# Output projection and MLP as one stream of weight pieces over three token chunks

**Profiler page.** How to read it: one execution, slowest core, us unless ns; L and a number is a source line. 1 busy time by engine, 2 the same in 40 slices (tenths; PEclk the granted TensorE clock), 3 DMA queues, 4 the chain that set the end, 5 groups by cost and what they waited for, 6 DMA issues and landing times. The chain is left out here.

```text
span 3750.1 us, 51020 instructions
## 1 busy us (share of the span) xinstructions
PE 3355.3 (89%) x19708; PEld 2831.6 (76%) x19708; DVE 1512.4 (40%) x2881; ACT 1206.4 (32%) x2580; POOL 674.5 (18%) x471
## 2 busy tenths in 40 slices
PE   5799999897689999999667999998976999999996
PEld 3478667686689999999644776676866899999995
DVE  2666333364343333333426653333634333333334
ACT  3255333132432222222232553331424322222222
POOL 1400110022321111111214001000313211111112
PEclk8899999998889999999868999999987899999998
DMA  6000211142211111111240001110422111111112
GB/s 240 7 13 1 64 42 33 36 165 80 95 63 45 45 34 45 45 45 34 95 185 19 1 9 56 42 40 29 165 79 98 60 45 45 45 34 45 45 34 101
DMA packets 127960, 224.95 MB, mean 60 GB/s; under 512 B 14672, under 2 KB 91744, under 8 KB 127712
## 3 DMA queue, kind: packets, MB, share of 16 engines
q1 hardware_dynamic: 127648, 222.62, 17.7%
q10 hardware_dynamic: 144, 0.13, 0.0%
HBM read 202.43 MB, written 25.01 MB: 61 GB/s over the span
## 5 line engine op out<-in xcount | busy, mean ns | idle before, releaser
L2061 DVE TENSOR_TENSOR mix<-mix,ps 128x512 f32<-128x512 f32 x576 | 395.1, 687 | 344.4 <-PE ps L2017 344.4
L2003 PE MATMUL ps<-h_hi,w_up_hi 128*128 128x384 f32 x1536 | 516.1, 336 | 9.9 <-PEq L512 9.9
L2003 PE MATMUL ps<-h_hi,w_up_lo 128*128 128x384 f32 x1536 | 515.6, 336 | 0.0
L2003 PE MATMUL ps<-h_lo,w_up_hi 128*128 128x384 f32 x1536 | 515.5, 336 | 0.0
L2017 PE MATMUL ps<-w_down_hi,u_lo 128*128 128x512 f32 x1152 | 448.8, 390 | 0.0
L2017 PE MATMUL ps<-w_down_lo,u_hi 128*128 128x512 f32 x1152 | 448.7, 390 | 0.0
L2017 PE MATMUL ps<-w_down_hi,u_hi 128*128 128x512 f32 x1152 | 448.1, 389 | 0.0
L2055 DVE TENSOR_TENSOR u_lo<-square,u_hi 128x384 fp32r<-128x384 f32 x192 | 132.4, 690 | 723.8 <-ACT u_hi L2037 723.8
L2003 PEld LDWEIGHTS ps<-h_hi,w_up_hi 128*128 128x128 f32 x1536 | 290.2, 189 | 11.9 <-issue 10.7
L2003 PEld LDWEIGHTS ps<-h_lo,w_up_hi 128*128 128x128 f32 x1536 | 290.1, 189 | 1.2
L2003 PEld LDWEIGHTS ps<-h_hi,w_up_lo 128*128 128x128 f32 x1536 | 290.0, 189 | 0.0
(11 more groups left out here) (275 smaller groups left out, 5632.7 us busy)
## 6 DMA issues: line engine op xcount, KB each, us to landing
ring<-in_w_ada SPq DMA_DIRECT2D x64, 512.0 KB, 4.9
w_up_raw<-in_w_ffn_up SPq DMA_DIRECT2D x32, 1024.0 KB, 5.4
w_down_raw<-in_w_ffn_down SPq DMA_DIRECT2D x32, 1024.0 KB, 5.0
w_ada_ring<-in_w_ada SPq DMA_DIRECT2D x32, 512.0 KB, 14.9
ring<-in_w_in SPq DMA_DIRECT2D x18, 512.0 KB, 5.2
in_x<-out_y_sample SPq DMA_DIRECT2D x16, 512.0 KB, 13.7
ring<-in_w_in SPq DMA_DIRECT2D x8, 1024.0 KB, 7.3
mix_x<-out_y_sample SPq DMA_DIRECT2D x16, 512.0 KB, 5.3
```

The source lines that it names most:

```text
L2003: mm = pe.matmul(ps[:, j % 3, 0:384], a[:, k, m * P:(m + 1) * P], b[:, k, n * 384:(n + 1) * 384], start=(k == 0 and a is up_hi and b is hi ...
L2061: dve.tensor_tensor(y, y, ps[:, 3 + j % 5, :], ALU.add).then_inc(sem("m_added"), 1)
```

**Starting point.**

| what | before |
|---|---|
| median of 3 runs | 3753.7 us (3752.19 to 3754.15) |
| the profiled execution's own time / span | 3751.82 us / 3750.1 us |
| PE busy | 3355.3 us (89%) |
| DVE / ACT / POOL busy | 1512.4 / 1206.4 / 674.5 us |
| mean granted TensorE clock | 0.941 |
| DMA | 224.95 MB, mean 60 GB/s |

**Reference program.**

```python
D_MODEL = 1024; SEQ = 128; DEC_SEQ = 1024; DEPTH = 2; D_FF = 4 * D_MODEL; N_MOD = 6

def rms_norm(x, g):
    xf = x.astype(jnp.float32)
    y = xf * lax.rsqrt(jnp.mean(xf * xf, axis=-1, keepdims=True) + EPS)
    return (y * g.astype(jnp.float32)).astype(x.dtype)

def modulation(cond, w_ada, b_ada):
    return jnp.split(jax.nn.silu(cond) @ w_ada + b_ada, N_MOD, axis=-1)

def squared_relu_mlp(h, w_up, w_down):
    return jnp.square(jax.nn.relu(h @ w_up)) @ w_down

def trunk_layer(x, mods, mixer, g_pre_mix, g_post_mix, g_pre_ffn, g_post_ffn, w_up, w_down):
    sh1, sc1, gt1, sh2, sc2, gt2 = mods
    mix_out, extras = mixer(rms_norm(x, g_pre_mix) * (1 + sc1) + sh1)   # ends in concatenate(heads) @ w_out
    x = x + gt1 * rms_norm(mix_out, g_post_mix)
    h = rms_norm(x, g_pre_ffn) * (1 + sc2) + sh2
    x = x + gt2 * rms_norm(squared_relu_mlp(h, w_up, w_down), g_post_ffn)
    return x, extras
```

**Change tried.** The hardware loop over layers becomes two written-out layers. The copy of the inputs to the outputs at the start goes: layer 0 reads the given inputs. Output projection, residual with norm, MLP and residual become one section, `tail()`. It works on three chunks of three tiles. The weights come in pieces of 128 rows by 1,024 columns (4 KB per partition) through a ring of three slots, for each chunk anew: 24 pieces of w_out, then 192 of the MLP, up and down by turns. A piece is loaded, cast (ACT) and subtracted (POOL), two pieces ahead of TensorE. The sums of a chunk stay in six PSUM banks, and no longer pass through SBUF after each group. The residual, the norm and the transposes of a finished chunk are laid over the steps after it (`BEGIN[e]` and the following); in layer 0 the residual after the MLP also makes the next layer's modulated input. For that the scan of layer 0 computes six modulation vectors, the last two of layer 1, at three scan steps per vector and not four. The next layer's first input weights are loaded within the MLP.

```diff
-        with nc.Fori(0, DEPTH) as l:
+        for l in range(DEPTH):
...
-                sp.dma_start(O["y_sample"], I["x_sample"]).then_inc(residual_copied, 16)
-                sp.dma_start(O["y_prompt"], I["x_prompt"]).then_inc(residual_copied, 16)
...
-                    mods = Modulation("mlp_mods", (3, 4, 2, 5),
+                    vectors = ((l, 2), (l, 5), (l, 3), (l, 4)) + (((l + 1, 0), (l + 1, 1)) if l + 1 < DEPTH else ())
+                    mods = Modulation("mlp_mods", vectors,
...
-                        v, q = divmod(i, 4)
-                        return range(v * KD + 3 * q, v * KD + min(3 * q + 3, KD)) if v < mods.n and q < 3 else ()
+                        v, q = divmod(i, 3)
+                        cuts_ = (0, 0, 4, 8) if v - 1 in mods.columns else (0, 3, 6, 8)
+                        return range(v * KD + cuts_[q], v * KD + cuts_[q + 1]) if v < mods.n else ()
...
+            def tail():
+                NG = D_FF // HID
+                GROUPS = 3 * NG
+                N_PIECES = 3 * KD + 4 * GROUPS
+                CW = 3 * P
...
+                BEGIN = [out_piece(n, KD - 1) + 1 for n in range(3)] + [down_piece(NG * (n + 1) - 1, 1) + 1 for n in range(3)]
+                STEPS = BEGIN[5] + 12
...
+                            def load_piece(i):
+                                slot = raw[:, i % 3, :]
+                                loaded = sem(f"piece_loaded{i % 3}")
+                                if i >= 3:
+                                    sp.wait_ge(sem("piece_lo"), i - 2)
...
+                            for i in range(N_PIECES):
+                                load_piece(i)
+                                if i == 2:
+                                    for u in range(3):
+                                        load_x(u)
+                                for u in at_step(i, 6):
+                                    store_x(u)
+                                for u in at_step(i, 8):
+                                    if u < 6:
+                                        load_x(u + 3)
+                                for u in at_step(i, -9):
+                                    if u >= 9:
+                                        load_x(u)
...
+                            def out(n, k):
+                                s = out_piece(n, k)
+                                pe.wait_ge(sem("piece_lo"), s + 1)
+                                for b in range(6):
...
+                                    pe.matmul(ps[:, b, :], a, w_hi[:, s % 3, cc], start=(k == 0), stop=False)
+                                    pe.matmul(ps[:, b, :], a, w_lo[:, s % 3, cc], start=False, stop=False)
+                                    mm = pe.matmul(ps[:, b, :], a_lo, w_hi[:, s % 3, cc], start=False, stop=(k == KD - 1))
+                                mm.then_inc(sem("piece_done"), 1)
+                                rounds(s)
...
+                            up(0, 0)
+                            up(0, 1)
+                            for j in range(GROUPS):
+                                for k in range(2):
+                                    down(j, k)
+                                    if j + 1 < GROUPS:
+                                        up(j + 1, k)
+                            for s in range(N_PIECES, STEPS):
+                                rounds(s)
...
+                            def piece_high(i):
+                                act.wait_ge(sem(f"piece_loaded{i % 3}"), 16 * loads_before(i))
+                                if i >= 3:
+                                    act.wait_ge(sem("piece_done"), i - 2)
+                                act.copy(w_hi[:, i % 3, :], raw[:, i % 3, :]).then_inc(sem("piece_hi"), 1)
...
+                            def piece_low(i):
+                                pool.wait_ge(sem("piece_hi"), i + 1)
+                                if i >= 3:
+                                    pool.wait_ge(sem("piece_done"), i - 2)
+                                pool.tensor_tensor(w_lo[:, i % 3, :], raw[:, i % 3, :], w_hi[:, i % 3, :].bitcast(F32), ALU.subtract).then_inc(sem("piece_lo"), 1)
...
+                            for s in range(STEPS):
+                                if s + 2 < N_PIECES:
+                                    piece_low(s + 2)
+                                for u in range(18):
+                                    e, i = u // 3, u % 3
+                                    if BEGIN[e] + (i + 1) // 2 == s:
+                                        inverse_root(ssq, rstd, u, sem("y_squares"), sem("y_rstd"))
+                                    if normed_again(e) and BEGIN[e] + 2 + i == s:
+                                        inverse_root(ssq2, rstd2, u, sem("x_squares"), sem("x_rstd"))
...
-            input_norm()
+            if l == 0:
+                input_norm()
             mixer_a()
...
-            out_projection()
-            residual_norm("mix", 0, True)
-            mlp()
-            mlp_memory.close()
-            residual_norm("mlp", 1, False)
+            tail()
             close_section()
```

More of the change, by code:

```diff
@@ L213, in build @@
         small = sb("small", [P, 256])
+        hT_at = nc.sbuf_base
+        hT = sb("hT", [P, KD, TOK])
+        ring_at = nc.sbuf_base
+        ring = sb("ring", [P, 2, KD, W_C])
+        hi = nc.alloc_sbuf_tensor_at("h_hi", [P, KD, TOK], F32R, offset=hT_at)
+        ring_lo = nc.alloc_sbuf_tensor_at("h_lo01", [P, 2, KD, W_C], F32R, offset=ring_at)
+        u_hi, u_lo = (nc.alloc_sbuf_tensor_at(f"u_{x}", [P, 2, 2, 384], F32R, offset=mix_at + i * 1536 * 4) for i, x in enumerate(("hi", "lo")))
         with nc.Block() as block:
@@ L279, in __init__ @@
                     self.n = len(vectors)
[L280 removed]
+                    self.gpre = sb(f"{tag}_g_preT", [P, self.n, KD], own)
                     self.bias = sb(f"{tag}_bias", [P, self.n, self.QUARTER], own)
                     self.row = sb(f"{tag}_row", [P, 2, self.QUARTER], own)
[L283 removed]
+                    self.gates = [v for v in range(self.n) if vectors[v][1] in (2, 5)]
                     self.columns = [v for v in range(self.n) if v not in self.gates]
+                    self.scales = [v for v in range(self.n) if vectors[v][1] % 3 == 1]
                     if self.gates:
@@ L1043, in _ @@
                                 for c, (o, n) in enumerate(cuts):
-                                    if c == 1:
+                                    if c == 1 and l == 0:
                                         pe.wait_ge(sem("a_w_loaded1"), 16)
@@ L1696, in _ @@
                                 apply(i)
+                            modulation(nw)
                         @block.scalar
@@ L1874, in _, with load_x @@
-                            sp.dma_start(raw_up[:, :, :], w_up[:, :, 0:HID]).then_inc(sem("m_up_loaded"), 16)
+                            def load_x(u):
+                                e, j = u // 3, u % 3
+                                if e >= 1:
+                                    sp.wait_ge(sem(f"x_stored{j}"), 16 * e)
+                                    if normed_again(e - 1):
+                                        sp.wait_ge(sem("normed"), u - 2)
+                                of = x_given if l == 0 and e < 3 else None
+                                sp.dma_start(x[:, j, :], x_tile(tile_of(u), of)).then_inc(sem(f"x_loaded{j}"), 16)
@@ new lines, in store_x @@
+                            def store_x(u):
+                                sp.wait_ge(sem("x_new"), u + 1)
+                                sp.dma_start(x_tile(tile_of(u)), x[:, u % 3, :]).then_inc(sem(f"x_stored{u % 3}"), 16)
+                            def load_piece(i):
[3 more added lines that the diff above has]
+                                    sp.wait_ge(sem("piece_lo"), i - 2)
+                                s = i - 3 * KD
+                                if s < 0:
+                                    k = i % KD
+                                    if k < 3:
+                                        sp.dma_start(slot[half(0)], w_out[k * HD:(k + 1) * HD, :]).then_inc(loaded, 16)
+                                        sp.dma_start(slot[half(1)], w_out[(3 + k) * HD:(4 + k) * HD, :]).then_inc(loaded, 16)
+                                    else:
+                                        r = 640 + (k - 3) * P if k < 6 else 384 + (k - 6) * P
+                                        sp.dma_start(slot, w_out[r:r + P, :]).then_inc(loaded, 16)
+                                elif up_at(i) is not None:
+                                    j, m = up_at(i)
+                                    o = j % NG * HID + m * P
+                                    sp.dma_start(slot.rearrange("p (k n) -> p k n", k=KD), w_up[:, :, o:o + P]).then_inc(loaded, 16)
+                                else:
+                                    j, k = ((s - 2) // 4, (s - 2) % 4 // 2) if s < 4 * GROUPS - 2 else (GROUPS - 1, s - 4 * GROUPS + 2)
```

(130 more changed lines are left out.)

559 lines of the change are left out of this document (208 added, 351 removed).

**Predicted.** The prediction took the MLP as TensorE-bound, with time to win between stages. Savings of 205 us, against 10 us of scan and 32 us of stalls, gave 163 us less net: 3590 us, range 3530 to 3650 us.

**After the run.** Change in run time: -4.0%.

The changed kernel takes 3603.76 us (median of 4 runs, 3599.41 to 3607.63) against 3752.94 us of the kernel before beside it; the ratio is 0.9602 with a 95% interval of 0.9586 to 0.9619. It is 149 us, or 4.0%, faster. The profiled execution has a span of 3602.3 us, against 3750.1 us.

The account below looks back on a forecast made before the run.

Parts of the forecast that it names:

- The layer border: End of layer 0, 95 us without dense TensorE work: shrinks to a three-tile chain and a section's start, 48 us less.
- The first residual: Between output projection and MLP, 57 us: becomes some 10 us of transposes in the stream, 48 us less per layer.
- the projection's matmuls: Matmuls of the output projection: 6 us less.
- The end: The 34 us without a matmul at the kernel's very end: halves, 17 us less.
- the head of the projection: Head of the output projection: loses 10 us per layer, 20 us in all.
- The start: Kernel start: without the copy the first loads come 18 us earlier.
- The scan: Scan of layer 0: takes 16 more modulation pieces, about 10 us more.
- The stalls: Around each residual, six inverse roots share POOL's queue with weight pieces: 3 us of stall per residual, 32 us in all.
- The other side: Weight stream: strict order through three slots, 0.5 us wait on each of 432 pieces, 216 us back, about 3806 us.

**Why the prediction was right.**

**The main cause.** The gain of 149 us comes from phases in which TensorE stood still or did a few transposes at half clock, between stages whose matmuls were already dense. TensorE's busy time hardly changed, 3355 to 3340 us; its idle time fell from 395 to 262 us, 133 of the 148 us that the span lost. The largest single part is the first residual with the projection: with it taken out of the stream alone the kernel took 3711.5 us, 108 us more than the changed kernel, of which some 15 us are a cold start of the MLP that the kernel before did not have. With the next layer's norm and modulation alone put back at the border it took 3637.5 us, 34 us more. Each undone part takes its stalls in the stream with it. Writing out the layers and dropping the copy, done alone to the kernel before, gave 21 us (0.9948 of its time). The three make 148 us (93, 34 and 21), but that they add up so closely is luck: each is uncertain by some 10 us, and they leave out most of the 18 us won at the end, the other 25 us of the border, half of the 16 us that mixers and scans lost, and the 12 us that the stream itself costs.

**The size.** I forecast 3590 us, and 3604 us were measured: 163 us were forecast and 149 measured. That they lie so close is in part luck, since several terms were off and cancelled:

- *The layer border, 48 us less.* It became 74 us shorter, 96 to 22 us. Behind the last matmul stand three tiles and not nine, and the input section with its loads is gone: with the next layer's norm and modulation put back, the border took 71 us, so 49 us hang on them and 25 us on the rest. The written-out loop is part of that rest: in the kernel before with the loop written out and the copy left out, the border took 89.5 us.
- *The first residual, 48 us less per layer, 6 us less for the projection's matmuls, and 32 us of stalls for all residuals.* That is 70 us on both layers together. The stretch from the first projection matmul to the last MLP matmul became 17 us shorter in layer 0 and 28 us in layer 1, 46 us together. Two costs that I had put at nothing make up most of the difference. The stream itself costs about 6 us a layer: an MLP in it without any transposes (layer 1, with the first residual taken out) took 801 us, and 795 before. And the second residual's transposes and stalls now lie in the MLP of layer 0: with the norm behind it put back at the border, that MLP took 808 us and not 823, and of these 15 us I had counted the stalls alone. There is also a slow start at each change of stage: the first projection piece takes 6.4 and 7.0 us and not 4.1, and 1.5 and 1.2 us go between the first two MLP pieces. The transposes are cheaper than I had put: four take 0.35 us in the stream, so the 72 of a residual take about 6 us and not 10.
- *The end, 17 us less, and the head of the projection, 20 us less in all.* They came to 18 and 15.5 us.
- *The start, 18 us less.* It was 10 us: mixer A began at 64 and not at 74 us. Without the copy the loads of the modulation weights and tiles still fill the DMA engines, with shares of 1.02 to 1.03 in the windows from 10 to 40 us.
- *The scan, 10 us more.* It was 5 us more in layer 0, and it took between 99 and 103 us (93.7 before) in the traces of the other kernels with the same scan. That the added modulation pieces cost it is not shown: without them, at three steps per vector, it took 98.2 us. The mixers ahead of it, which the change hardly touches, took 5 us more in each layer; with the layers written out and the copy left out, and nothing else, they took 4 and 2 us more, so a part comes with that. Why is open.

**The stalls.** The step that was mis-sized in its parts is POOL's queue: six inverse roots around each residual stand in it among the weight pieces, and I put 3 us of stall on each residual. I put 2.8 us on a root, as in the residuals of the kernel before, and expected TensorE to wait for weight pieces. In the stream a root takes 1.5 us on average, and TensorE never waits for a piece after the first of each layer. It waits at the transposes, which stand in its own order three steps after the chunk's end, for the normalised tile: 3.1 to 3.8 us at a time, and behind some of these waits the clock falls (mean 0.83 over 10 us around one of them, between the levels of 2.4 and 1.2 GHz). The cause is nevertheless mostly the roots, which I had named: with them left out the kernel took 3575.6 us, 28 us less, of which 5 us lie at the border and the end, where roots go too; the forecast was 32 us for all stalls. How much is the roots' own time and how much their place among the pieces is not shown. What stays is a chain through VectorE. Its operations stretch while POOL subtracts a piece (2.83 us for a normalisation that takes 0.74 us alone). With that normalisation on ScalarE, where it took 1.15 us, ScalarE waited for POOL's root: the stream became 10 us shorter in the trace, but the border and the mixers took that back, and the whole time did not move (3603.7 us). With the transposes two steps later the wait for the tile halved, and the kernel took 3590.0 us, 14 us less; 6 us of what was won came back as a wait for VectorE to empty the bank of the transposes.

**The other side.** The strongest way to a slower kernel was that every piece passes load, cast and subtraction in strict order through three slots, which at 0.5 us of wait per piece would have given 216 us back. In the steady stream an up and a down piece take 4.19 and 4.12 us on TensorE, and 96 such pairs make 798 us, against 792 us for the 16 steady groups of 49.5 us of the MLP before. So the stream costs 5 to 6 us a layer, 0.03 us a piece.

**What to carry to other kernels.**

Look for the stretches in which the bottleneck engine does not run dense, and price them from the first and last dense instruction around them: here 57 us (twice) and 96 us were visible in windows, and hiding them was most of the gain, though only 17 and 28 us of the two times 57 were won. Work that is hidden in an in-order stream is paid for again where the busy engine takes part in it: place its share (here the transposes) late enough for the chain behind it (two steps later gave 14 us here), and check every engine's queue in that place for the small operations that stand behind large ones. And when a large change is priced from its parts, expect errors of 20 us on either side that cancel: here the border gave 26 us more than forecast and the stretch of projection and MLP 24 us less.

**What the runs showed of the hardware.**

VectorE and POOL held each other up when both worked in SBUF. The subtraction of the hidden values' high part (128x384) took 690 ns on average before and 1388 ns in the changed kernel, with POOL busy for 11 of 20 us in place of 4.6:

```profile
L2055 DVE TENSOR_TENSOR u_lo<-square,u_hi 128x384 fp32r<-128x384 f32 x192 | 132.4, 690 | 723.8 <-ACT u_hi L2037 723.8
```

```profile
L2100 DVE TENSOR_TENSOR u_lo<-mix,u_hi 128x384 fp32r<-128x384 f32 x192 | 266.6, 1388 | 1212.7 <-ACT u_hi L2002 1212.7
```

A normalisation of 128x1024 took 0.74 us where POOL did not subtract, and 2.83 us where it began 0.07 us behind a subtraction of POOL's that took 2.35 us. The other way round, a subtraction of POOL's that began 0.35 us behind an addition of VectorE's of 1.23 us took 3.15 us in place of 2.40. The Trainium skill's page "SBUF — State Buffer", section "SBUF: two separate sides", says that GpSimd and VectorE, in its 2-port modes or with two SBUF inputs, share a port pair that is locked for a whole instruction and not shared by bandwidth. The trace agrees: the two operations stretched by 2.09 and 0.75 us, and 2.28 and 0.88 us were left of the other instruction when they began.

The smallest operations of POOL show the same. An inverse root (two operations on 128x1) took 0.19 and 0.55 us in the changed kernel where VectorE was idle (at 1821.87 us), and 1.29 and 1.53 us where VectorE worked beside it (at 1825.77 us).

A stall can cost more than itself, but need not. Behind the one of 3.30 us at 1296.43 us the next piece took 5.50 us in place of 4.19, with a mean clock of 0.83 in the 10 us around it; the first four transposes took 0.77 us there and 0.35 us later. Behind the stall of 3.11 us at 936.01 us the granted clock stayed at 1.00 and the next piece took 4.19 us. With the roots left out, a stall of 1.96 us was followed by a clock of 0.81 over 5 us and a piece of 5.82 us.
